# Two sample rows fewer before the norm, and prompt U rows 28 instead of 24 ahead

## The edit

`A_ADDS` puts 45 instead of 47 sample adds into the slots of merge and projection. With `N_ADDS` (2, unchanged) and `LATE` (8 instead of 6) this leaves 9 adds between the norm and the first search, as before, and 8 instead of 6 behind the search. `AHEAD` is 28 instead of 24: dot n + 28 is done in the step of V row n, and 28 dots come before the first step.

```diff
-AHEAD = 24
+AHEAD = 28
...
-A_ADDS = [0, 0, 0, 1] + [2] * 12 + [1] * 3 + [2, 2, 1] * 3 + [2, 1] + [1, 0]
+A_ADDS = [0, 0, 0, 1] + [2] * 12 + [1] * 3 + [2, 1] * 5 + [1] + [1, 0]
...
-LATE = 6
+LATE = 8
```

## The program it belongs to

```python
q = jnp.dot(xb, w_q).reshape(128, 8, 2, 128)
v1, i1 = lax.top_k(q[:, :, 0] @ k1.T, 16)      # 128 sub-keys each
v2, i2 = lax.top_k(q[:, :, 1] @ k2.T, 16)
top, pos = lax.top_k(v1 + v2 (all 256 pairs), 16)
eidx = (i1 * 128 + i2)[pos]
act = gelu(einsum('td,thkd->thk', xb, u_tab[eidx]))
out = einsum('thk,thkd->td', softmax(top) * act, v_tab[eidx])
```

## Baseline

| | |
|---|---|
| Time, median of 3 runs | 2612.37 us (2610.8 to 2613.42) |
| Profiled execution | 2609.26 us, span 2607.3 us |
| TensorE, VectorE, GpSimd busy | 85%, 59%, 34% |
| Indirect gathers (q0) | 725.66 MB, 67.6% of the 16 DMA engines' span |
| HBM read | 943.10 MB, 364 GB/s over the span |

### One profiled run, no edit

One profiled execution on the slowest core, in us unless ns is written; L12 is line 12 of the kernel. 1 busy time (PEld: TensorE's weight loads), 2 busy tenths in 40 slices (PEclk: granted clock), 3 DMA queues, 4 the chain that ended last, 5 costly groups with the idle time before them and its releaser, 6 DMA issues.

```text
span 2607.3 us, 23666 instructions
## 1 busy us (share of the span) xinstructions
PE 2218.9 (85%) x9004; PEld 1303.3 (50%) x9004; DVE 1536.4 (59%) x2413; ACT 204.3 (8%) x383; POOL 894.8 (34%) x828
## 2 busy tenths in 40 slices
PE   8999999988779999998998876877767777778777
PEld 6666667752228888787883332333323333223322
DVE  7799840110037776667966666566666666655655
ACT  0111110210000000001111000000000000000000
POOL 0111110110002353424537544454444554435542
PEclk9999999998899999999998999999999999999989
DMA  5233357979999999999899999999999999999997
GB/s 214 78 138 111 131 221 273 368 309 421 419 398 421 419 421 422 421 421 415 361 385 398 422 421 422 422 421 421 419 416 421 411 418 421 416 423 414 414 422 323
DMA packets 138234, 952.21 MB, mean 365 GB/s; under 512 B 16417, under 2 KB 19233, under 8 KB 30113
## 3 DMA queue, kind: packets, MB, share of 16 engines
q0 software_dynamic: 101376, 725.66, 67.6%
q1 hardware_dynamic: 36770, 225.40, 21.9%
HBM read 943.10 MB, written 6.85 MB: 364 GB/s over the span
## 4 chain that ended last, share of the span: by engine, by line
DMA 48%; PE 21%; DVE 17%; POOL 8%; issue 5%; ACT 0%; SPq 0%; DVEq 0%; POOLq 0%; ACTq 0%
DMA arena<-in_peer_u,arena 37%; PE ps L624 7%; POOL arena L1499 6%; DMA arena<-in_peer_v,arena 5%; DVE arena L1931 5%; PE ps L686 4%; DMA arena<-in_w 3%; DMA arena<-in_cache 3%; PE ps L601 2%; PE ps L835 1%; PE ps L768 1%; POOL arena L1462 1%; DVE arena L1867 1%; DVE arena L1848 1%; PE ps L644 1%
## 5 line engine op out<-in xcount | busy, mean ns | idle before, releaser
L1082 PE MATMUL ps<-arena 128*128 128x512 f32 x1952 | 918.2, 622 | 280.1 <-DVE arena L1945 266.3
L1931 DVE CUSTOM_DVE_ANT_0 arena<-arena 128x2048 f32<-128x2048 f32 x256 | 585.9, 2291 | 441.4 <-DMA arena<-in_peer_u,arena 441.2
L1082 PEld LDWEIGHTS ps<-arena 128*128 128x128 f32 x1952 | 372.5, 198 | 825.5 <-issue 825.2
L601 PE MATMUL ps<-arena 128*128 128x256 f32 (+1 forms) x2560 | 570.9, 384 | 8.1 <-DVE arena L1894 5.5
L601 PEld LDWEIGHTS ps<-arena 128*128 128x128 f32 x2560 | 487.7, 191 | 83.2 <-DVE arena L1894 5.9
L1499 POOL DMA_INDIRECT arena<-in_peer_u,arena x256 | 323.2, 1263 | 586.1 <-DVE arena L1931 544.0
L1499 POOL DMA_INDIRECT arena<-in_peer_v,arena x256 | 305.5, 1194 | 104.4 <-issue 70.4
L1462 POOL DMA_INDIRECT arena<-in_peer_u,arena x64 | 90.1, 1408 | 376.2 <-PE ps L925 179.1
L624 PE MATMUL ps<-arena 128*128 128x320 f32 x768 | 216.3, 437 | 0.0
L1848 DVE CUSTOM_DVE_ANT_0 arena<-arena 128x2048 f32<-128x2048 f32 x64 | 146.3, 2292 | 75.0 <-DMA arena<-in_peer_u,arena 74.8
L1867 DVE SCALAR_TENSOR_TENSOR arena<-arena 128x2048 f32<-128x2048 f32 x63 | 148.2, 2352 | 55.5 <-DMA arena<-in_peer_v,arena 53.2
(11 more groups left out here) (261 smaller groups left out, 1426.7 us busy)
## 6 DMA issues: line engine op xcount, KB each, us to landing
arena<-in_w SPq DMA_DIRECT2D x188, 1024.0 KB, 9.5
arena<-in_cache POOLq DMA_DIRECT2D x48, 768.0 KB, 8.1
arena<-in_cache POOLq DMA_DIRECT2D x16, 1024.0 KB, 7.7
arena<-in_w SPq DMA_DIRECT2D x16, 768.0 KB, 8.5
arena<-in_peer_u,arena POOLq DMA_INDIRECT x320, 17.2
arena<-in_peer_v,arena POOLq DMA_INDIRECT x320, 18.4
out_kv<-arena SPq DMA_DIRECT2D x4, 960.0 KB, 10.1
arena<-in_xT SPq DMA_DIRECT2D x4, 640.0 KB, 7.8
```

The source lines that it names most:

```text
L601: ins = pe.matmul(out, lhs(k), rhs(k), start=(k == 0), stop=(k == n - 1))
L1082: ins = pe.matmul(ps[:, b0 + q, :], diag[:, e % DIAGS, :], vb[v][:, q * 512:(q + 1) * 512], start=False, stop=True, skip_group_check=True)
L1931: dve.tensor_tensor_reduce(ub[k], ub[k], htok[n // EXPERTS], 1.0, 0.0, ALU.mult, ALU.add, act_[:, place:place + 1]).then_inc(u_used, 1)
```

## Expected

From the merge on it took the DMA engines as the bound, in merge and projection TensorE too. From 2612.4 us, adds about +1, AHEAD's moved rows 0 and searches 2 us gave 2615 us, range 2606 to 2627.

## On the chip

The edit cost 0.56% of the run time.

The changed kernel took 2625.86 us (2622.98 to 2630.47), against 2611.69 us for the kernel before, measured beside it: a ratio of 1.0056, 95% interval 1.0043 to 1.0068, about 14 us slower. Its profiled execution has a span of 2622.7 us, 15.4 us more than before.

What follows compares the result with a forecast made beforehand.

Steps and rivals of the forecast that it cites:

- the adds only shift idle time: Projection to first search: two adds fewer before the norm, gathered later, -2 us at the search, +4 us at the norm, about +1 us.
- the gain at the search: First search: the two rows gathered later fill most of its 3.2 us of idle DMA time, -2 us.
- the later start of TensorE is free: Before the first V step: four U rows (10 us of DMA) move ahead, TensorE starts V rows about as much later, 0.
- the loss per search: At each of 13 searches the DMA queue just about runs dry: 0 to 1 us each, taken as 2 us in all.
- the pause of 13 us: GpSimd at the search: last pair issued at 1446.83, next gather at about 1460.8, pausing 13 us instead of 10.0 us.
- the strongest on the other side: Queue runs dry by 1 us at every search: 2612.4 + 13 + 1, about 2626 us; slower by over 0.2%: 0.35.

Runs made afterwards that it cites:

- run 28: Not a follow-up run: in "the dots run 28 U rows ahead", run is a verb and 28 is the lead of the changed kernel (24 before), 2625.86 us.

## Afterwards

### Why the time rose, and what the prediction had of it

**The main cause.** The changed kernel is 14 us slower because GpSimd, 13 times, waits for the end of a search that VectorE has only begun. With a lead of 28 (the dots run 28 U rows ahead of the V rows) the first U row of head h+2 is the next gather in GpSimd's order when VectorE begins the search that makes its index. The gathers go out in the kernel's fixed order, so the V rows behind it wait too: 13 times GpSimd stood 12.9 us until the search ended, where it had stood 10.0 us before, with one pair of rows fewer in flight. The queue ran dry at the end of the pause (267 GB/s for 5 us at the first search), and from 1450 to 2550 us the transfers moved 454.4 MB in place of 460.7 MB, which is 15.2 us at 421 GB/s. Two runs show that it is the index: with the lead of 28 kept and each search put one dot sooner, the kernel took 2612.05 us; with a lead of 27, 2612.56 us. In both, the wait for a search was gone. With the lead of 28 and the adds left as they were, the whole loss was there (2629.3 us).

**That the adds only shift idle time was right in the sum.** The forecast was that two adds fewer before the norm let the norm start at most 1.1 us sooner, win 2 us at the first search and lose up to 4 us at the norm, +1 us in all. With the adds moved alone the gap at the search gave 4.2 us (8.45 MB in place of 6.68 MB) and that at the norm took 3.6 us (4.22 MB in place of 5.73 MB), and the time was 0.9997 of before (0.9987 to 1.0006). So the gain at the search was put at half its size, but nothing is left of either part that the time would show. Here, holding work back gained nothing, since the same bytes had to move and as much idle time opened elsewhere.

**That the later start of TensorE is free was right.** The forecast gave 0 for four U rows moved ahead of the first V step. TensorE waited 26.6 us in place of 10.7 us before its first V rows, and up to 1450 us the transfers had done the same work (97.2 and 97.05 MB from 1200 us on). The run with 28 rows ahead and earlier searches, 1.0002 of before, confirms it.

**The step that was mis-sized is the loss per search.** The forecast named the mechanism and the pause of 13 us (12.9 measured), but put the loss at 0 to 1 us per search and took 2 us for all 13 searches, which gave 2615 us. It gave no reason for 2 us, and its own figures say more: a pause of 13 us and an issue of 2.94 us, against six rows in flight that last 15 us, leave the queue dry for 0.9 us at each search, some 12 us in all. Measured were 15.2 us, or 1.17 us at each search. That is the case which the forecast had called the strongest on the other side (1 us each, 2626 us); that its total also fits within 1 us is in part luck, since it added 1 us for the adds, which no run shows, and put the searches 2 us below what was measured.

The trace of the changed kernel shows where the 1.17 us lie. What was missing against 421 GB/s was added up over the 13 searches. In the 5 us from the start of the first gather behind the pause it was 14.1 us, against 2.8 us in the kernel before: the dry queue, about 0.9 us more per search, as the forecast's own figures have it. In the 5 us behind that it was 0.7 us, against 2.2 us. From 10 to 20 us behind the start of that gather it was 8.4 us, against 2.6 us: a second dip, some 0.45 us per search, of which the forecast had nothing. Together that is 15.6 us more than before, about the loss. A slow refill of the queue fits this second dip. At the first search the four gathers behind the pause took 2.74, 2.10, 2.10 and 2.79 us to issue, each 0.3 us after the last, about as long as the 2.5 us that a row takes to move, so the queue could not build up at once. At the eight searches whose fourth gather took 2.7 us or more, the second dip was 0.55 to 1.3 us; at the five where it took 0.94 us, at most 0.5 us. No run changed the duration of an issue, so this part is not shown to be the cause.

The kernel before lay close to this limit. What counts, as far as the trace shows, is the pause and the issue behind it together, since at the first search the rate was still down to 66 GB/s in the very us in which that issue ended: 10.0 and 2.94 us before, 10.5 and 2.44 us with a lead of 27, 11.0 and 2.44 us at most searches with the earlier search, all without a difference in the time of the kernel that could be measured, and 12.9 and 2.74 us in the changed kernel, where each cost 1.17 us. Six rows of 2.5 us each last 15 us.

The Trainium skill, page "SBUF — State Buffer", section "Who interferes with whom", says that a VectorE instruction with two SBUF inputs contends with a GpSimd instruction that reads SBUF. The trace agrees as far as it goes: at the first search of the changed kernel an issue took 0.94 us while VectorE was idle and 2.1 to 2.8 us beside dots, which read two buffers, and each of these four slow issues ended 0.81 us after the end of a dot. No run took the dots away to show that they are the cause.

### What to carry to other kernels

A deeper lead on one stream also moves its requests for whatever makes their addresses. Find the last lead at which the next request still waits for a free buffer and not for its index; here it is 27, and one row more cost 0.5%. If more lead is wanted, move the producer of the index too: each search one dot sooner gave all of it back. The longer lead itself won nothing here (2612.05 us against 2611.58 us).

### What the runs showed of the hardware that was not expected

The DMA share hides a part of the loss. At 1485 to 1490 us the 16 engines show a share of 0.99 at 365 GB/s, against 1.01 to 1.02 at 419 to 424 GB/s in full flow. So a share near 1.0 does not by itself say that the transfers ran at the full rate; why the engines were slower there is not shown. Over the long stretch the bytes moved (460.75 and 454.37 MB) tell the difference plainly, while the digits of the page's DMA row in that stretch, up to about 2540 us, are all 9 in both kernels.
